# Layout of a two-layer convolutional decoder step: equal column blocks, reversed samples, small products inside large ones

## What was changed

- `thirds(n)`: every large product but A uses three equal blocks of n/3 columns, each at the start of its own PSUM bank; readouts use a view over three banks (`spread`, `by3`), so prompt and sample columns leave in one operation.
- Sample tokens lie from the last back, so that their tail rows stand next to the prompt's; `conv3`, `taps`, the pool windows and the state rows follow. The short convolution's two tails become one transpose.
- One `LO = 30` for both layers; layer 1's `LO_GLU`, `LO_SHORT`, `LO_POOL` are 30 too, layer 0's `LO_SHORT` is 27. The two extra columns are zeroed through R0 in layer 1.
- `between`: K5, `csum` and the Q products are issued after 8 of the 16 pieces of another product, into the buffer that product doesn't use. K5 goes into B0, `csum` into C2, Q1 into H5, the other Q into B3, B4 and B5.
- The 16 shifted copies are issued half by SP and half by ScalarE, on two semaphores.
- The first `x_add` behind the last up-projections comes ahead of the gating multiply.
- The row products start before the last residual add, and the 16-row block is the last.

```diff
-LO_GLU, LO_SHORT, LO_POOL, LO = (0, 32), (28, 32), (15, 32), (30, 32)
-LO_DOWN = 32
+LO_GLU, LO_SHORT, LO_POOL = (0, 30), (27, 30), (15, 30)
+LO = 30
+FIRST = 32
...
+    def thirds(n):
+
+        return [(512 * b, b * (n // 3), n // 3) for b in range(3)]
+
+    def spread(ps, n):
+
+        return ps.rearrange("p (b c) -> p b c", b=3)[:, :, 0:n // 3]
+
+    def by3(ap):
+        return ap.rearrange("p (b c) -> p b c", b=3)
...
-    rows_y = [(2 + 128 * i, 128, yp_d, 128 * i) for i in range(8)] + [(1026, 16, yp_d, 1024), (NP - KEEP, 128, ys_d, 0)]
+    rows_y = [(2 + 128 * i, 128, yp_d, 128 * i) for i in range(8)] + [(NP - KEEP, 128, ys_d, 0), (1026, 16, yp_d, 1024)]
...
+    def shifts(q, l, i):
+
+        for j in (2 * q, 2 * q + 1):
+            for s in range(4):
+                yield slot(12 + j)[32 * s:32 * s + 32, 0:SHIFT_W], vbf(i)[32 * j:32 * j + 32, s:s + SHIFT_W], (l, i, j, s)
...
-                shifts(l, i)
+                sp.wait_ge(*dve_done.at("v", l, i))
+                if i > 0:
+                    sp.wait_ge(*pe_done.at("K", l, i - 1))
+                for dst, src, key in shifts(0, l, i):
+                    sp.dma_start(out=dst, in_=src).then_inc(*shifted[0].hit(*(key[:2] if key[2:] == (1, 3) else key)))
...
+        def between(user, freed):
+
+            k = uses[0] % 2
+            s, key = uses[1 + k]
+            pe.wait_ge(*s.at(*key))
+            uses[1 + k] = freed
+            tile_of[user] = pAB[k]
+            return pAB[k]
...
+            blocks = [(c0, c0, n) for c0, n in cols(T - lo)] if key[0] == "A" else thirds(T - lo)
             for k in range(16):
                 if gates is not None:
                     pe.wait_ge(*act_done.at(*gates, k))
-                for c0, n in cols(T - lo):
-                    ins = pe.matmul(ps[:, c0:c0 + n], lhsT=wr[:, half * 8 + k, :], rhs=hT[:, k, lo + c0:lo + c0 + n], start=(k == 0), stop=(k == 15))
+                if k == 8 and middle is not None:
+                    middle()
+                for p0, c0, n in blocks:
+                    ins = pe.matmul(ps[:, p0:p0 + n], lhsT=wr[:, half * 8 + k, :], rhs=hT[:, k, lo + c0:lo + c0 + n], start=(k == 0), stop=(k == 15))
...
-            tails(("ev", "H", l, i), [(0, E[i % 2][:, 1042 - 2 * l:1044 - 2 * l], 2), (1, E[i % 2][:, S_OFF + 128:S_OFF + 160], 32)])
+            tails(("ev", "H", l, i), [(0, E[i % 2][:, S_OFF[l] - 2:S_OFF[l] + 32], 34)])
...
             for i in range(6):
-                proj(("C", l, i), LO_SHORT[l])
+                proj(("C", l, i), LO_SHORT[l], middle=norm_sum if i == 2 else None)
...
-                proj(("H", l, i), LO_SHORT[l])
+                proj(("H", l, i), LO_SHORT[l], middle=(lambda: pool_product(l, 1)) if i == 5 else None)
                 state_T(("ss", l, i))
-                if i == 0:
-                    conv31(l, 5)
...
-                proj(("B", l, i), LO[l])
+                if i == 0:
+                    proj(("B", l, i), LO, middle=lambda: conv31(l, 5))
+                elif i in pool_before:
+                    proj(("B", l, i), LO, middle=lambda: pool_product(l, pool_before[i]))
+                else:
+                    proj(("B", l, i), LO)
...
+        first_row[0] = uses[0] % 2
         for ti, (c0, n, _d, _r) in enumerate(rows_y):
-            ps = pRow[ti % 2]
+            ps = pRow[(ti + first_row[0]) % 2]
             if ti >= 2:
                 pe.wait_ge(*dve_done.at("y", ti - 2))
-            elif ti == 0:
-                pe.wait_ge(*dve_done.at("ev", "D", LAST, NG - 2, 15))
             for kc in range(16):
+                if ti == 0 and kc == 0:
+                    pe.wait_ge(*dve_done.at("ev", "D", LAST, NG - 2, 14))
+                if ti == 0 and kc == (12 if first_row[0] == 0 else 15):
+                    pe.wait_ge(*dve_done.at("ev", "D", LAST, NG - 2, 15))
...
                     conv_out(l, i - 1)
+                act.wait_ge(*dve_done.at("v", l, i))
+                if i > 0:
+                    act.wait_ge(*pe_done.at("K", l, i - 1))
+                for dst, src, key in shifts(1, l, i):
+                    act.dma_start(out=dst, in_=src).then_inc(*shifted[1].hit(*(key[:2] if key[2:] == (3, 3) else key)))
...
-                    v.tensor_tensor(out=Eb[:, lk - KEEP:NP - KEEP], in0=ps[:, 0:NP - lk], in1=R0[:, lk:NP], op=MUL).then_inc(*dve_done.hit())
-                    v.tensor_tensor(out=Eb[:, FS_OFF + 32:FS_OFF + 160], in0=ps[:, NP - lk:T - lk], in1=R0[:, NP:T], op=MUL).then_inc(*dve_done.hit("ev", "U", l, f, side))
+                    v.tensor_tensor(out=by3(Eb[:, 0:W]), in0=spread(tile_of[("U", l, f, side)], W), in1=by3(R0[:, LO:T]), op=MUL).then_inc(*dve_done.hit("ev", "U", l, f, side))
...
+                if f == NF - 1:
+                    x_add(None, ("D", l, NG - 2, 0), 0)
                 v.wait_ge(*act_done.at("silu", l, f))
```

More of the change, by code:

```diff
@@ L242, in _emit @@
     fst_in = [sig(f"ffn_state_landed{k}", 16) for k in range(2)]
-    shifted = sig("shifted_copies_landed", 16)
+    shifted = [sig(f"shifted_copies_landed{k}", 16) for k in range(2)]
     wrow_in = sig("row_weights_landed", 16)
@@ L513, in norm_sums @@
             key = ("S", norm)
-            n = T - lo
-            rest = n - 1024
+            width = (T - lo) // 3
             pe.wait_ge(*dve_done.at("n", norm, 15))
@@ L519, in norm_sums @@
             b0, b1 = bank(key, (act_done, key)), bank(key, (act_done, key))
-            spare = tile_of[after][:, 1536 - rest:1536]
-            c = lo - KEEP
-            for dst, c0, m in ((b0, c, 512), (b1, c + 512, 512), (spare, c + 1024, rest)):
+            spare = [tile_of[after][:, 512 * b + width:512 * b + 512] for b in range(2)]
+            tile_of[key] = []
+            c0 = 0
+            for dst, m in ((b0, 512), (b1, 512), (spare[0], 512 - width), (spare[1], W - 1536 + width)):
                 ins = pe.matmul(dst[:, 0:m], lhsT=onesB[:], rhs=fin_n[:, c0:c0 + m], start=True, stop=True)
+                tile_of[key].append((dst[:, 0:m], c0, m))
+                c0 += m
             ins.then_inc(*pe_done.hit(*key))
-            tile_of[key] = spare
         def state_T(key):
@@ L610, in _, with norm_sum @@
                     conv31(l, i - 1)
+            def norm_sum():
+                ps = between(("csum", l), (act_done, ("csum", l)))
+                pe.wait_ge(*dve_done.at("csum", l, 5))
+                for p0, c0, n in thirds(W):
+                    ins = pe.matmul(ps[:, p0:p0 + n], lhsT=onesB[:], rhs=slot(15)[:, c0:c0 + n], start=True, stop=True)
+                ins.then_inc(*pe_done.hit("csum", l))
             for i in range(6):
-                proj(("C", l, i), LO_SHORT[l])
+                proj(("C", l, i), LO_SHORT[l], middle=norm_sum if i == 2 else None)
                 if i == 0:
@@ L653, in _ @@
                         pe.wait_ge(*s.at(*ev))
-                    for c0, n in cols(T - LO[l]):
-                        ins = pe.matmul(ps[:, c0:c0 + n], lhsT=wr[:, half * 8 + k, :], rhs=slot(kslot[k])[:, c + c0:c + c0 + n],
+                    for p0, c0, n in thirds(W):
+                        ins = pe.matmul(ps[:, p0:p0 + n], lhsT=wr[:, half * 8 + k, :], rhs=slot(kslot[k])[:, c0:c0 + n],
                                         start=(j == 0), stop=(j == 15))
@@ L722, in norm_root @@
         def norm_root(norm, lo):
-            rest = T - lo - 1024
-            inverse_root(("S", norm), ((pC, 0, 1024), (tile_of[("S", norm)], 1024, rest)), R0[:, lo:T], 1.0 / D)
+            inverse_root(("S", norm), [(src, R0[:, lo + c0:lo + c0 + n]) for src, c0, n in tile_of[("S", norm)]], R0[:, lo:T], 1.0 / D)
         def state_copy(key, dst, freed):
@@ L981, in conv_sum @@
                 v.wait_ge(*dve_done.last())
[L982 removed]
+                v.tensor_tensor(out=slot(15) if i == 5 else tb1, in0=tb1, in1=E[2][:, 0:W], op=ADD).then_inc(*dve_done.hit("csum", l, i))
             def norm_in(i):
@@ L1146, in _ @@
                                 continue
-                            for dc in range(16):
-                                x_add(2 * l + 2 if g == NG - 1 else None, ("D", l, g, dc), dc, LO_DOWN)
+                            for dc in range(1 if g == NG - 2 else 0, 16):
+                                x_add(2 * l + 2 if g == NG - 1 else None, ("D", l, g, dc), dc)
         v.wait_ge(*fng_in.at("fng"))
```

237 lines of the change are left out of this document (105 added, 132 removed).

## The program it belongs to

```python
h = rmsnorm(x, norm1_g); proj = h @ w_in                 # 2048 -> 4352
y_pool  = multiscale_pool(u_pool)                        # windows 2, 4, 8, 16; then 4 maps of 128x128
y_sconv = gate_b * conv3(gate_c * h_b)                   # 768 channels, depthwise, causal
v = glu_a * sigmoid(glu_g)
y_cconv = silu(rmsnorm(conv31(v) + cconv_b))             # 768 channels, 31 taps
x = x + concat(y_pool, y_sconv, y_cconv) @ w_out         # 2048 -> 2048
up = conv3(rmsnorm(x, norm2_g) @ w_up)                   # 2048 -> 2 * 5632
x = x + (silu(up[:5632]) * up[5632:]) @ w_down           # 5632 -> 2048
```

## Where the time went without the edit

| What | Value |
|---|---|
| median of the two runs shown | 3095.03 us (3093.76 to 3096.3) |
| the profiled execution's own time | 3095.7 us |
| its span on the slowest core | 3094.1 us (other cores from 3086.0) |
| mean granted TensorE clock of the cores | 0.996 to 0.998 |
| ScalarE, GpSimd busy | 22%, 15% |
| HBM read, written | 403.56 MB, 17.02 MB |

### Its profile

How to read it: one execution, slowest core, us unless ns; L and a number is a source line. 1 busy time by engine, 2 the same in 40 slices (tenths; PEclk the granted TensorE clock), 3 DMA queues, 4 the chain that set the end, 5 groups by cost and what they waited for, 6 DMA issues and landing times.

```text
span 3094.1 us, 48555 instructions; the slowest of 8 cores (3086.0 to 3094.1 us)
## 1 busy us (share of the span) xinstructions
PE 3039.3 (98%) x19283; PEld 1604.8 (52%) x19283; DVE 1776.6 (57%) x2348; ACT 668.3 (22%) x823; POOL 463.0 (15%) x430
## 2 busy tenths in 40 slices
PE   7999999999999999999999999999999999999998
PEld 5555455555555555555455555555555555555554
DVE  4886424773575377267578653367537626745753
ACT  4212123220221022022242212232112202201213
POOL 1111111111111111111211111111111111111120
PEclk9999999999999999999999999999999999999999
DMA  9866676667775876776698666677677677768673
GB/s 186 125 90 68 62 73 67 67 64 72 71 76 57 77 72 60 75 72 64 79 113 123 63 69 68 64 71 72 60 74 72 63 74 70 71 62 81 68 107 124
DMA packets 824884, 243.19 MB, mean 79 GB/s; under 512 B 803260, under 2 KB 815412, under 8 KB 822068
## 3 DMA queue, kind: packets, MB, share of 16 engines
q0 software_dynamic: 745632, 191.13, 64.8%
q1 hardware_dynamic: 74744, 47.18, 5.9%
q10 hardware_dynamic: 4284, 1.77, 0.3%
HBM read 403.56 MB, written 17.02 MB: 136 GB/s over the span
## 4 chain that ended last, share of the span: by engine, by line
PE 94%; DVE 3%; ACT 1%; issue 1%; DMA 0%; SPq 0%; DVEq 0%; ACTq 0%
PE ps L508 61%; PE ps L679 22%; PE ps L655 8%; PE ps L552 1%; PE ps L697 1%; DVE sb_mix L965 0%; PE ps L690 0%; DVE sb_mix L968 0%; PE ps L591 0%; SPq L397 0%; DVE sb_xT L932 0%; DVE sb_ar L1077 0%; DVE sb_mix L972 0%; DMA sb_mix<-xp 0%; DVE sb_ar L1153 0%
## 5 line engine op out<-in xcount | busy, mean ns | idle before, releaser
L508 PE MATMUL ps<-sb_hT,sb_wr 128*128 128x512 bf16 (+5 forms) x11712 | 1957.8, 329 | 15.0 <-DVE sb_ar L1078 6.0
L508 PEld LDWEIGHTS ps<-sb_hT,sb_wr 128*128 128x128 bf16 x11712 | 1016.1, 98 | 944.0 <-issue 24.3
L679 PE MATMUL ps<-sb_mix,sb_wr 128*128 128x512 bf16 (+1 forms) x4032 | 676.1, 329 | 5.1 <-DVE sb_xT L914 5.1
L906 DVE SCALAR_TENSOR_TENSOR sb_ar<-sb_ar,sb_vecs 128x1040 f32<-128x1040 f32 (+1 forms) x752 | 571.8, 823 | 175.9 <-ACT sb_ar L786 175.5
L914 DVE TENSOR_TENSOR sb_xT<-ps,sb_xT 128x1168 f32<-128x1168 f32 (+1 forms) x176 | 241.7, 1374 | 597.6 <-PE ps L679 419.2
L679 PEld LDWEIGHTS ps<-sb_mix,sb_wr 128*128 128x128 bf16 x4032 | 349.9, 98 | 330.0 <-issue 10.3
L786 ACT ACTIVATE sb_ar<-sb_ar,sb_vecs 128x1040 f32<-128x1040 f32 (+1 forms) x188 | 218.5, 1162 | 1302.3 <-DVE sb_ar L1127 1282.5
L463 POOL DMA_DIRECT2D sb_wr<-w_up x176 | 200.9, 1141 | 1127.2 <-PE ps L508 914.5
L1126 DVE TENSOR_TENSOR sb_ar<-ps,sb_R 128x1042 f32<-128x1042 f32 (+1 forms) x176 | 218.8, 1243 | 191.9 <-PE ps L508 185.8
L655 PE MATMUL ps<-sb_mix,sb_wr 128*128 128x512 bf16 (+2 forms) x1536 | 255.7, 328 | 0.0
L463 POOL DMA_DIRECT2D sb_wr<-w_down x144 | 143.8, 999 | 627.6 <-PE ps L679 353.5
(11 more groups left out here) (101 smaller groups left out, 1010.6 us busy)
## 6 DMA issues: line engine op xcount, KB each, us to landing
sb_wr<-w_up POOLq DMA_DIRECT2D x176, 512.0 KB, 6.9
sb_wr<-w_in POOLq DMA_DIRECT2D x68, 512.0 KB, 6.7
sb_wr<-w_down POOLq DMA_DIRECT2D x96, 352.0 KB, 5.3
sb_wr<-w_out POOLq DMA_DIRECT2D x32, 512.0 KB, 6.5
sb_mix<-sb_ar SPq DMA_DIRECT2D x192, 66.9 KB, 2.4
sb_mix<-xp SPq DMA_DIRECT2D x8, 1024.0 KB, 9.7
yp<-sb_mix SPq DMA_DIRECT2D x5, 1024.0 KB, 3.9
sb_wr<-w_down POOLq DMA_DIRECT2D x16, 224.0 KB, 5.4
```

The source lines that it names most:

```text
L508: ins = pe.matmul(ps[:, c0:c0 + n], lhsT=wr[:, half * 8 + k, :], rhs=hT[:, k, lo + c0:lo + c0 + n], start=(k == 0), stop=(k == 15))
L679: ins = pe.matmul(ps[:, c0:c0 + n], lhsT=wr[:, half * 8 + k, :], rhs=slot((f0 + k) % 16)[:, u:u + n], start=(k == 0), stop=(k == nf - 1))
L906: v.scalar_tensor_tensor(out=d, in0=ext[:, e0 + t * sh:e0 + t * sh + dn], scalar=V((wname, t), ci), in1=d, op0=MUL, op1=ADD).then_inc(*dve ...
```

## Forecast, written ahead of the run

TensorE, busy 98% of the span, was taken as the bound. Terms +12.2, +0.8, -12.0, -6.2, -6.4, -3.2 and -1.4 sum to -16.2 from 3095.7, giving 3079.5, forecast as 3079 us; range 3060 to 3098.

## Timing with the edit

The edit hardly moved the run time (-0.41%).

The changed kernel takes 3082.28 us, the kernel before 3094.81 beside it; their ratio is 0.9959, with a 95% interval of 0.9947 to 0.997. That is 12.5 us off, 3.3 above the 3079 forecast and within its range. The profiled execution took 3083.07 us, its span 3081.5 on core 2, granted clock 0.997. Some executions of every kernel had one die or both at a lower clock and took up to 3680 us; comparisons leave them out, and every time given here is the median of the others.

The account below looks back on a forecast made before the run.

Parts of the forecast that it names:

- What bounds it: Whole kernel: TensorE, busy 98% of the span; time moves through the products' rate and the places where TensorE stands still.
- Streaming, +12.2: Layer 1's large products: losing the start at column 32 brings them to layer 0's slower rate, +12.2 us; thirds count nothing.
- The rival that nothing new is paid in layer 1: Layer 1's products: the start costs nothing new, so +12.2 becomes +1.6, whole 3068 us; chance 0.14.
- that of thirds clean everywhere: All large products: thirds run at the clean rate, -16 instead of +12.2, whole 3051 us; chance 0.08.
- The rival of dearer thirds: Products in thirds: each piece off the grid pays anew; at 4 ns a three +23 us, whole 3102; chance 0.14.
- Small products, -12.0: Mixers, Q and csum inside other products: ten TensorE stalls go, 10.4 us shown plus 10 x 0.16.
- K5 inside B0, +0.8: Mixers at H1: later K5 delays taps(5) and B0's readout by 0.4 us, +0.8 for both layers.
- Copies, -6.2: First conv31 of each layer: two issuing queues remove TensorE's waits on copies and slow matmuls, -6.2 us.
- The rival that the landings are the limit: Shifted copies: both queues' copies land no sooner, whole 3085 us, within the forecast's edge; no separate chance given.
- Early add, -6.4: Third down-product after the last up-projections: 2.8 us less waiting, and clock losses of 1.8 in each layer gone.
- Rows and end, -3.2: Row products and end: -1.7 us from starting before the last add, -1.5 from a smaller last block.
- Tails, -1.4: Short convolution's tails: one 34-column transpose for two, 12 x 0.12 us, -1.4.

Follow-up runs that it names:

- two grid experiments: Changed kernel with blocks of 512, 512, 146: rows and starts on 16 bytes, 3058.4 us; the same with column 30 at byte 72, 3074.1 us.
- old blocks: Changed kernel with column blocks of 512, 512 and 146 and one-run readouts instead of three equal blocks: 3084.11 us, ratio 0.9964.
- one queue: Changed kernel with all 16 shifted copies issued by SP again: 3087.65 us, ratio 0.9974.
- the experiment: Changed kernel with the old row order at the end: row products wait for the last add, 16-row block last but one; 3084.66 us, a single execution.

## Afterwards

### Why the prediction was right, and where it missed

**What bounds it:** right. TensorE sets the time, at 99% busy, through the rate of the products and the stalls between them.

**Streaming, +12.2: right in size and cause.** Layer 1 went to 183.86 for 1104, its FFN up to the last up-projection by +8.3 for a forecast of +8.8. The two grid experiments show the cause, which had been read from a single pair of rows: where `hT`'s columns start. The rival that nothing new is paid in layer 1 (3068) and that of thirds clean everywhere (3051) fell with the 183.86. Thirds, taken at nothing, in fact saved 2 us. The rival of dearer thirds (3102) fell too: 499.6 ns for three, not 504.

**Small products, -12.0: right.** Undoing them costs 11.2 to 12.2, and no wait on ScalarE took their place.

**K5 inside B0, +0.8: the term that was mis-sized.** It cost 2.8: 1.1 in waits and 1.65 in clock. The step took the slip of VectorE's taps (0.4 each, measured 0.5) and left the clock alone, because the window with 1.62 of idle stood at 1.00. Yet the same prediction had a row with 2.0 idle and a clock of 0.79, and its own sum set the new idle at about 2.0. The step that failed is the pricing of a wait at its length alone. The fall is a chance, though, not a certainty: behind the same 2.0 us at H1 in layer 1 the clock fell on all eight cores of the changed kernel, and on one of eight with the old blocks and with one queue.

**Copies, -6.2: right for the slowest core**, 5.4 by the medians and 6.3 by the waits. The rival that the landings are the limit would have left 3085. The Trainium skill ("Trainium Kernel Development and Optimization", Key Constraints) has several queues save issue time only: 11.9 us of issues became two of 6.7 side by side and a landing went from 2.4 to 3.7, so this trace agrees, and issue time was what held K0.

**Early add, -6.4: right in size, partly by luck.** Against the kernel before, the two stages gained 5.95, near the forecast. Undoing the early add alone gives 4.6: the waits (2.7 for 2.8) and layer 0's clock (1.65 for 1.8), but nothing of layer 1's clock, which the step had hung on the same wait. In the late-add kernel layer 1 is idle for 2.0 us as it was before, and its window shows 1.00, where the kernel before had 0.79. The step read both falls from core 1 and took them as what the waits bring. They are what these waits can bring: core 0 of the same execution had the same waits and neither fall. Behind a wait cut to 1.7 us or less no trace shows a fall; that the slowest core had both falls to lose was luck.

**Rows and end, -3.2: right** by the chain (3.1), and 2.8 by the chains of the experiment: 1.3 for the wait, where 1.7 had been forecast, and 1.4 for the smaller last block, where it was 1.5.

**Tails, -1.4:** not tested alone; the trace has 12 such transposes instead of 24.

**Left out:** G, A and K of layer 0 gained 1.1 less than forecast. The trace shows where most of it is, a new wait on a state row at L563, on two of the eight cores (2 and 5), for which the prediction had no term:

```profile
80.48 0.29 PE L563 MATMUL ps<-sb_identF,sb_ar 120*128 120x120 f32 x1 [0.77 <-DMA sb_ar<-st_cconv]
```

**The sum.** By the table 3.6 us of the forecast 16.2 are missing. C, H and B lack 2.2, of which K5's 2.0 above its term is most. G, A and K lack 1.05, of which the L563 wait is 0.8; the start lacks 0.6, of which 0.5 is the first load of `xp`, for which TensorE waits 10.4 us instead of 9.9; the rest 0.7. Against them stands 1.0 in the FFNs, from the thirds. No experiment tested the start or the rest. That the verdict is no change within 2% was safe: 2% is 62 us, and all terms together are 16.

### What to carry to other kernels

When two stages with the same product run at different rates, compare the byte addresses of the moving operand before anything else: padding the rows and shifting the first column here was worth 24 us, where the whole change brought 12.5. Price an idle stretch of TensorE by its length and by the matmuls behind it, since half a microsecond more of waiting can cost 1.65 of clock. Read that price on every core: a fall seen on the slowest core may be missing on the one beside it with the same wait. A small product belongs inside a large one only if what its reader then delays on VectorE has room: cut the reader's work so that the next readout goes between.

### What the runs showed of the hardware

- A bf16 product over 1170 columns in three matmuls takes 495.0 ns when every start is a multiple of 16 bytes, and 499.6 to 500.6 ns with the other starts tried, byte 72 included (183.85 for 1104). With 3 slots of 11 on the grid it takes 500.6 as well, 492.8 for those and 503.5 for the others. Each buffer pays by itself: with `hT` off the grid, products from `mixR` kept 87.12 for 528.
- Equal blocks raise the busy time of the weight loads from 1609.9 (old blocks) to 1782.5 us, 52% to 58%, and cost nothing: products took 0.2% less. The busy share of weight loads is no measure of time here.
- Behind an idle of 1.9 to 2.1 us between products the granted clock fell in 48 of 144 cases, behind 3.0 to 3.1 in 7 of 16, behind 1.4 to 1.7 in none of 112. Cores of one execution with the same code and the same idle differed. In this range the length of the idle alone did not decide; a fall cost 1.65 us, once 2.8.
- Sixteen copies of 67 KB take 10 to 12 us to issue on one queue and 6.7 us on each of two; the median landing goes from 2.4 to 3.7 us, and the products that need all of them start sooner.
